# Gate scatter: the hi and lo products of a token accumulated in the same PSUM columns

**Profiler page.** How to read it: one execution, slowest core, us unless ns; L and a number is a source line. 1 busy time by engine, 2 the same in 40 slices (tenths; PEclk the granted TensorE clock), 3 DMA queues, 4 the chain that set the end, 5 groups by cost and what they waited for, 6 DMA issues and landing times.

```text
span 1677.3 us, 23407 instructions
## 1 busy us (share of the span) xinstructions
PE 1539.3 (92%) x8070; PEld 1277.8 (76%) x8070; DVE 1338.0 (80%) x2291; ACT 719.9 (43%) x1113; POOL 1015.8 (61%) x724
## 2 busy tenths in 40 slices
PE   7998999999999999998798798978798889799798
PEld 5876778888878888877687687867687778687687
DVE  5585766778998999899388787867787879788797
ACT  3644433334455555543344343433343334344343
POOL 3633213336987777786576666766676767676660
PEclk8999998999999999999899989989899999899899
DMA  8335446224768889896698988989898999899893
GB/s 302 129 94 170 148 153 215 76 89 129 244 213 270 283 272 305 276 305 213 238 360 324 342 300 329 335 312 341 289 362 329 338 350 336 306 358 355 302 379 136
DMA packets 219588, 444.68 MB, mean 265 GB/s; under 512 B 22360, under 2 KB 128984, under 8 KB 219232
## 3 DMA queue, kind: packets, MB, share of 16 engines
q1 hardware_dynamic: 174432, 309.04, 54.1%
q0 software_dynamic: 45056, 134.38, 21.7%
HBM read 407.68 MB, written 35.67 MB: 264 GB/s over the span
## 4 chain that ended last, share of the span: by engine, by line
PE 61%; DVE 16%; another core or an unknown queue 11%; issue 5%; ACT 3%; DVEq 2%; DMA 2%; SPq 0%; ACTq 0%
PE ps L1491 9%; PE ps L1489 9%; PE ps L1490 8%; PE ps L1803 4%; PE ps L1738 4%; PE ps L1739 4%; PE ps L1740 4%; PE ps L1787 3%; PE ps L1793 3%; PE ps L1790 3%; DMA ada<-w_ada 2%; PE ps L1752 2%; PE ps L1573 2%; ACT whi L911 1%
## 5 line engine op out<-in xcount | busy, mean ns | idle before, releaser
L629 POOL TENSOR_TENSOR wlo<-raw,whi 128x1024 fp32r<-128x1024 f32 x178 | 434.7, 2460 | 310.2 <-ACT whi L700 309.8
L1489 PE MATMUL ps<-ahi,whi 128*128 128x256 f32 (+1 forms) x1296 | 412.0, 318 | 94.3 <-ACT gout L933 75.9
L663 POOL DMA_INDIRECT rows<-w_stream,row_at x256 | 281.4, 1099 | 216.1 <-DVE ps L1422 121.9
L1491 PE MATMUL ps<-ahi,wlo 128*128 128x256 f32 (+1 forms) x1296 | 406.2, 313 | 0.2
L1490 PE MATMUL ps<-alo,whi 128*128 128x256 f32 (+1 forms) x1296 | 406.4, 314 | 0.0
L1489 PEld LDWEIGHTS ps<-ahi,whi 128*128 128x128 f32 x1296 | 257.9, 199 | 121.4 <-ACT gout L933 83.1
L669 POOL DMA_INDIRECT coef<-gelu_spill,coef_at x256 | 282.9, 1105 | 78.0 <-issue 78.0
L1490 PEld LDWEIGHTS ps<-alo,whi 128*128 128x128 f32 x1296 | 258.3, 199 | 14.1
L1491 PEld LDWEIGHTS ps<-ahi,wlo 128*128 128x128 f32 x1296 | 257.8, 199 | 11.2 <-issue 0.3
L1422 DVE SCALAR_TENSOR_TENSOR ps<-rows,coef,ps 128x1024 f32<-128x1024 f32 x252 | 256.9, 1019 | 11.1
L700 ACT ACTIVATE whi<-raw 128x1024 fp32r<-128x1024 f32 x176 | 186.2, 1060 | 153.3 <-PE ps L1740 90.8
(11 more groups left out here) (244 smaller groups left out, 2423.6 us busy)
## 6 DMA issues: line engine op xcount, KB each, us to landing
raw<-w_stream SPq DMA_DIRECT2D x304, 512.0 KB
values_in<-w_stream SPq DMA_DIRECT2D x128, 512.0 KB
ada<-w_ada SPq DMA_DIRECT2D x32, 512.0 KB, 4.2
gelu_spill<-gout SPq DMA_DIRECT2D x64, 256.0 KB, 5.5
gate_spill<-gblock SPq DMA_DIRECT2D x8, 2048.0 KB, 10.6
gates<-gate_spill SPq DMA_DIRECT2D x32, 512.0 KB
ada<-w_ada SPq DMA_DIRECT2D x32, 256.0 KB, 7.2
rows<-w_stream,row_at POOLq DMA_INDIRECT x256
```

The source lines that it names most:

```text
L629: g.tensor_tensor(wlo[:, s, :], raw[:, s, :], whi[:, s, :].bitcast(F32), ALU.subtract)\
L663: g.indirect_dma_start(rows[slot][:, :], None, w_front.rearrange("c p n -> (c p) n"), bass.IndirectOffsetOnAxis(row_at[:, t * P + n:t * P ...
L1489: mm(out, shi, mhi, start=n == 0, stop=False)
L1491: last = mm(out, slo, mhi, start=False, stop=n == len(pairs) - 1)
```

**Timings so far.**

| what | value |
|---|---|
| median of 3 runs | 1682.63 us (1678.7 to 1688.27) |
| profiled execution, its own time | 1680.17 us |
| profiled execution, its span | 1677.3 us |
| TensorE (PE) busy | 1539.3 us, 92% |
| VectorE (DVE) busy | 1338.0 us, 80% |
| ScalarE (ACT) busy | 719.9 us, 43% |
| GpSimd (POOL) busy | 1015.8 us, 61% |
| scatter products (L1752), first and last start | 503.2 and 703.2 us |

**Reference program.**

```python
eidx = jnp.take_along_axis(cand_i, pos, axis=-1)        # 128 experts of a token
g = jax.nn.softmax(top_s, axis=-1)                      # 128 gates of a token
u = eu[it]                                              # chosen rows of expert_u
a = jax.nn.gelu(einsum('ckd,cd->ck', u, ht)) * gt
out = einsum('ck,ckd->cd', a, ev[it])                   # chosen rows of expert_v
```

**Modification.** The low product of a token no longer has PSUM columns of its own. It is a second matmul that accumulates on the high product, in the same 128 columns. A group's 8 tokens then fill two banks in place of four, and groups alternate between banks 0, 1 and banks 2, 3. ScalarE's copy is the only one that reads the sums out, and VectorE's additions (`add_lo`) are gone. The counts of the semaphore that frees the banks follow.

```diff
-        def group_sums(part, half):
-            both = ps[:, 2 * half:2 * half + 2, :].rearrange("p b (t n) -> p (b t) n", n=2 * NK)
-            return both[:, :, part * NK:(part + 1) * NK].rearrange("p t n -> p n t")
+        def token_sums_of(s, k):
+            return ps[:, s % 2 * 2 + k // 4, k % 4 * NK:(k % 4 + 1) * NK]
+
+        def group_sums(s, half):
+            return ps[:, s % 2 * 2 + half, :].rearrange("p (t n) -> p n t", n=NK)
...
-                sp.wait_ge(scat_added, 8 * b + 10)
+                sp.wait_ge(scat_taken, 8 * b + 12)
...
-            act.sem_inc(scat_added, 2)
+            act.sem_inc(scat_taken, 4)
...
-                    a.activation(group_gates(s, half), group_sums(0, half), ACT.Copy).then_inc(scat_hi_taken, 1)
+                    a.activation(group_gates(s, half), group_sums(s, half), ACT.Copy).then_inc(scat_taken, 1)
...
-            def add_lo(g, s):
-                for half in range(2):
-                    dve.wait_ge(scat_hi_taken, g * 2 + (half + 1))
-                    v.tensor_tensor(group_gates(s, half), group_gates(s, half), group_sums(1, half), ALU.add)\
-                     .then_inc(scat_added, 1)
-
...
-                    add_lo(i * TAKE_GROUPS + s, s)
...
-                        pe.wait_ge(scat_added, g * 2 + (k // 4 + 1))
-                    last = mm(ps[:, k // 2, k % 2 * 2 * NK:(k % 2 + 1) * 2 * NK], o[:, 0:NK], o[:, NK:3 * NK],
-                              start=True, stop=True)
+                        pe.wait_ge(scat_taken, g * 2 + (k // 4 + 1))
+                    mm(token_sums_of(s, k), o[:, 0:NK], o[:, NK:2 * NK], start=True, stop=False)
+                    last = mm(token_sums_of(s, k), o[:, 0:NK], o[:, 2 * NK:3 * NK], start=False, stop=True)
...
-            pe.wait_ge(scat_added, 2 + 2 * GROUPS)
+            pe.wait_ge(scat_taken, 4 + 2 * GROUPS)
```

More of the change, by code:

```diff
@@ L366, in build @@
         scat_done = sem("scat_done")
-        scat_hi_taken = sem("scat_hi_taken")
-        scat_added = sem("scat_added")
+        scat_taken = sem("scat_taken")
         gate_stored = [sem(f"gate_stored{b}") for b in range(2)]
```

**Forecast.** The prediction took TensorE, busy without gaps where the change acts, as the bound. The kernel before at 1682.6 us plus 27 us for the added products gave 1710 us, with a range of 1690 to 1720 us.

**Effect.** New time over old: 1.0125, so slower.

The kernel with the change takes 1700.9 us (median of 10 runs, 1692.3 to 1710.8), the kernel before 1680.7 us (median of 10, 1668.9 to 1689.0). The ratio is 1.0125, with a 95% interval from 1.0088 to 1.0161: slower by 15 to 27 us. The profiled execution took 1703.9 us, its span is 1702.1 us. Every ratio and interval here leaves out the executions in which the chip was in a slower state, while the medians of the experiments' comparisons take all of them in.

A forecast was written before the change was run, and what follows sets the result against it.

The forecast's parts named there:

- TensorE bounds the stage and VectorE does not: Scatter stage: TensorE is busy 25.00 of 25.00 us, so VectorE's dropped additions, 41 us over 32 groups, are off the path.
- A new product costs 105 to 119 ns because of its weight load: Scatter products: each 128-column product takes 105 to 119 ns, a token's pair 210 to 238 ns, 91 to 119 ns more.
- Plain f32 products, read as 131 ns (128 columns) and 123 ns (one column), suggest a floor: Plain f32 products on TensorE: 16.8 us / 128 and 7.9 us / 64 only suggest a floor set by the weight load.
- 23 to 30 us more for TensorE: Scatter products: 91 to 119 ns more a token over 256 tokens, 23 to 30 us with no slack to hide it.
- The way to a result that is not slower: Scatter: load hides, pair 130 ns, TensorE pays 3 us, later stages tighter, about 1683 us; faster 0.03, within 0.5% 0.11.
- Later stages begin later by the same amount: Stages after the scatter: they start later by the 23 to 30 us that TensorE's products add.

**Why the prediction was right.**

The prediction said 1710 us, with a range of 1690 to 1720 us, and slower with a chance of 0.86. The measured time is 1700.9 us, against 1680.7 us before.

The main cause of the outcome: TensorE is busy for the whole of the scatter stage, and a short product there costs its weight load. The change gives each of 256 tokens two weight loads in place of one, at 112 ns for each load and product, where the old 256-column product took 119 ns with its load in it. (Both prices run from a group's first start to the start of the second slab product behind it, less the usual 0.23 us between slab products: 1.79 us for 16 products after, 0.95 us for 8 before.) That is 105 ns more a token, or 27 us. The stage grew from 200 to 227.5 us. With a token's product split in two and nothing else changed, the scatter products stretched over 227.6 us and the kernel took 1704.4 us; with the change and only 64 of the 128 weight columns in each load, they fell back to 202.2 us; with the change and half of the streamed columns they stayed at 226.4 us.

- TensorE bounds the stage and VectorE does not: right. The additions left out alone, 37 us of VectorE's busy time, gave 1683.0 us against 1682.2 us (ratio 1.0016, interval 0.9974 to 1.0057).
- A new product costs 105 to 119 ns because of its weight load: right, it is 112 ns, or 108 ns if a group is only measured to the start of the next slab. The upper end had its row, the old product's own spacing. For the lower end of 105 ns no row was named. In the Trainium skill, the page "TensorE: Matmul & The Clock Gate", section "LDWEIGHTS (loading the stationary operand)", gives a load as its columns divided by 1.2, in ns: 107 ns for 128 columns and 53 ns for 64. The 112 ns measured are 5 ns above that rule, and the 59 to 63 ns with 64 columns are 6 to 10 ns above it. The same page's section "Back-to-back issue gap" has 81 ns for a sustained stream of loads and 128-column products; here such a product took 112 ns, and the measurement decides.
- Plain f32 products, read as 131 ns (128 columns) and 123 ns (one column), suggest a floor: the idea was right, the reading was not. It divided the busy time of a group by its products, and busy time runs to the modelled end of a batch's last product, behind the start of the next one. The starts of one such batch of eight before are below this list. It takes 319.23 - 318.42 = 0.81 us, or 101 ns each, up to the next product, and (319.55 - 318.42 - 0.23) us / 8, about 112 ns each, by the same measure as the prices above. So a plain f32 product of 128 columns cost as much as the change's float32r product, and read this way it would have named the price. The one-column products came from a stretch at a granted clock of 0.83 (40 to 50 us), another reason to read them with care.
- 23 to 30 us more for TensorE: right. The stage grew by 27.5 us, a term that the prediction put at 27.
- The way to a result that is not slower, a load that hides after all and a pair of products at 130 ns: it did not happen, the pair costs 224 ns.
- "Later stages begin later by the same amount": not so in the traces. The first product of the last stage started 18.6 us later (813.5 us against 794.9 us) where the scatter stage was 27.5 us longer, and the last stage was then 6.2 us longer itself.

```profile
318.42 1.05 PE L1712 MATMUL ps<-keys,pq 128*128 128x128 f32 x8
319.23 0.48 PE L1489 MATMUL ps<-ahi,whi 128*128 128x512 f32 x1
319.55 0.40 PE L1490 MATMUL ps<-alo,whi 128*128 128x512 f32 x1
```

The profiled executions can be cut into four parts: up to the first scatter product's start, from there to the last one's, from there to the first product of the last stage (the hand-over), and from there to the end. In us:

| kernel | before the scatter | scatter | hand-over | last stage | span |
|---|---|---|---|---|---|
| before | 503.4 | 199.8 | 91.7 | 882.4 | 1677.3 |
| additions left out alone | 500.9 | 199.8 | 91.7 | 878.3 | 1670.7 |
| change, half of the weight columns | 499.8 | 202.2 | 90.2 | 877.9 | 1670.1 |
| change | 500.3 | 227.5 | 85.7 | 888.6 | 1702.1 |
| product split alone | 501.3 | 227.6 | 85.3 | 890.2 | 1704.4 |
| change, half of the streamed columns | 501.8 | 226.4 | 86.4 | 902.5 | 1717.1 |

The hand-over is 4 to 6 us shorter in the three kernels with a long scatter stage. It waits for more than TensorE: the first product of the last stage needs VectorE to have finished picking the experts.

The wait of that product for ScalarE's high part of `prod`, looked up from 703 to 900 us before and from 727 to 925 us after, shows it: engine, line, releaser, us in total, times, longest. Before:

```profile
PE ps L1787 <- ACT phi L924: 5.2, 1, 5.2
```

After:

```profile
PE ps L1781 <- ACT phi L925: 0.7, 1, 0.7
```

`phi` waits for `prod`, and `prod` stands behind the picking in VectorE's program. From its first instruction's start to the start of the instruction behind it, the picking took 87.9 us before (from 704.9 us on) and 83.3 us after (from 728.1 us on), 4.6 us less, though its code didn't change. It also began 0.3 us after the last product started in place of 1.7 us, as the last addition is gone. Where the 4.6 us are, VectorE's instruction groups in the picking show: operation, shapes, count, busy us, mean ns. Before:

```profile
L1281 DVE TENSOR_TENSOR hit<-pos_of,slot_of 128x4096 bf16<-128x4096 bf16 x2 | 8.7, 4346 | 0.1
L1276 DVE CAST pos_of<-pos_ab 128x128 bf16<-128x128 uint32 x4 | 7.4, 1888 | 0.1
```

After:

```profile
L1282 DVE TENSOR_TENSOR hit<-pos_of,slot_of 128x4096 bf16<-128x4096 bf16 x2 | 6.6, 3316 | 0.5 <-issue 0.4
...
L1277 DVE CAST pos_of<-pos_ab 128x128 bf16<-128x128 uint32 x4 | 3.1, 824 | 0.1
```

These two groups are 6.4 us shorter; others give some of it back (another instruction's two executions went from 3.0 to 4.2 us). The shorter picking doesn't come from the missing additions. With the additions left out alone it took 89.3 us, and with the product split alone, the additions kept, 81.7 us. It goes with where the picking falls against GpSimd's subtractions, which the last section shows.

None of this explains why 20 us were measured where the scatter stage gives 27. In the profiled pair the hand-over's 6.0 us and the last stage's 6.2 us cancel, and the distance of 24.8 us is the stage's 27.7 us (by the starts of its products) less 3.1 us by which the kernel before began its scatter later. The last stage was longer in all three kernels with a long scatter stage, and what makes it so stays open. The interval of the result, 15 to 27 us, reaches to the 27 us forecast, and the kernel before alone ranged over 20 us in its ten runs. So the growth of the stage is shown by experiment, and the distance between 27 and 20 us is not explained.

**What to carry to other kernels.**

- On an engine that has no idle time in a stage, count instructions and weight loads first. Taking work off an engine beside it is worth nothing there, however busy that engine looks.
- Splitting a matmul along its streamed columns repeats its weight load. Whether the load shows depends on the streamed width: here a product with a load of 128 weight columns cost 119 ns with 256 streamed columns, and still 112 ns with 128 and 111 ns with 64.
- To price a product, take the distance between starts, up to the second product behind the group. Busy time divided by the count is too high for short batches: it gave 131 ns where the starts give 112 ns.

**What the runs showed of the hardware.**

The price of back-to-back products with a load each, all at a granted clock of 1.00, from the starts inside a group (in brackets, from its first start to the second slab product behind it, less 0.23 us): 119 ns for 256 streamed columns and 128 weight columns, by either measure; 112 ns (112) for 128 and 128; 111 ns (112) for 64 and 128; 60 ns (63) for 128 and 64. Plain f32 data with 128 and 128 cost about 112 ns by the measure in brackets.

Small VectorE instructions lasted about as long as a GpSimd instruction beside them, or a fifth of a microsecond. The timelines of VectorE and GpSimd show it in the casts that made most of the shorter picking, with start and duration in us. Before:

```profile
723.88 16.39 POOL L629 TENSOR_TENSOR wlo<-raw,whi 128x1024 fp32r<-128x1024 f32 x6
...
728.87 4.73 DVE L1276 CAST pos_of<-pos_ab 128x128 bf16<-128x128 uint32 x2
```

After:

```profile
748.62 2.46 POOL L630 TENSOR_TENSOR wlo<-raw,whi 128x1024 fp32r<-128x1024 f32 x1
...
751.37 0.45 DVE L1277 CAST pos_of<-pos_ab 128x128 bf16<-128x128 uint32 x2
...
751.58 11.67 POOL L630 TENSOR_TENSOR wlo<-raw,whi 128x1024 fp32r<-128x1024 f32 x4 [0.50 <-ACT whi L701]
```

The two casts took 4.73 us beside subtractions of GpSimd that followed each other, and 0.45 us where they started while GpSimd stood still for 0.50 us. In the second half of the picking an instruction that masks positions went the other way, from 0.22 us between two subtractions before to 2.42 us beside one after. Before:

```profile
771.51 0.22 DVE L1273 TENSOR_SCALAR pos_ab<-pos 128x128 uint32<-128x128 uint32 x1
```

After:

```profile
789.32 2.45 POOL L630 TENSOR_TENSOR wlo<-raw,whi 128x1024 fp32r<-128x1024 f32 x1 [0.26 <-ACT whi L701]
789.43 2.42 DVE L1274 TENSOR_SCALAR pos_ab<-pos 128x128 uint32<-128x128 uint32 x1
```

In the Trainium skill, the page "SBUF — State Buffer", section "SBUF: two separate sides", says that VectorE (in some modes, and with two inputs from SBUF) and GpSimd share one pair of memory ports, and that the one that comes second is blocked for the whole instruction of the first; these rows agree. A chain of such small instructions can so be some us longer or shorter by its phase against GpSimd. The casts above alone are 4.3 us of it; that the phase made the 4.6 us was not tried by an experiment.
